# State-space preparation beside a feed-forward stage: 24 operations from VectorE to GpSimd, the rest spread over more pieces

### Which function is being tuned?

```python
def swiglu(x, w1, w3, w2):
    return (jax.nn.silu(x @ w1) * (x @ w3)) @ w2

def s5_mixer(x, w_in, lam_re, lam_im, log_dt, b_re, b_im, c_re, c_im, d_skip, w_glu):
    ...
    lam = lax.complex(lam_re.astype(f32), lam_im.astype(f32))
    dt = jnp.exp(log_dt.astype(f32))[:, None]
    a_bar = jnp.exp(lam * dt)
    b_bar = ((a_bar - 1.0) / lam)[..., None] * lax.complex(b_re.astype(f32), b_im.astype(f32))
    c = lax.complex(c_re.astype(f32), c_im.astype(f32))
    steps = jnp.arange(1, CHUNK + 1, dtype=f32)[:, None, None]
    a_pow = jnp.exp((lam * dt)[None] * steps)
    ...
```

### What was edited?

The six operations for `b_bar` and the eighteen for the powers times `c` go to a new function on GpSimd, as eight complex half products of three operations each. It begins when the coefficients are there (after piece 22) and stops after half of its work until ScalarE has written all of the masked copies (piece 39). The inputs of `b_bar` lie in other places, so that GpSimd finds them undisturbed, and a temporary of its own lies in `spare`. VectorE's other operations of the preparation are dealt out over more pieces: the reciprocal in two halves at pieces 12 and 13, the half products and turns two pieces apart, the last turn at piece 51 instead of 44. ScalarE's exponentials and sines move with them. TensorE and ScalarE wait for GpSimd's 24th operation before they use its results, ScalarE at the end of the stage.

```diff
-            if s == 8:
-                dve_link(v, v.reciprocal(kk_, kk_))
+            if s in (12, 13):
+                part = slice(NP2 // 2 * (s - 12), NP2 // 2 * (s - 11))
+                dve_link(v, v.reciprocal(kk_[:, part], kk_[:, part]))
...
-            if s == 17:
-                v.tensor_tensor(bbar_r, b1_re[:, :, :], st1(rho), ALU.mult)
-            if s == 18:
-                dve_link(v, v.tensor_tensor(m1[:, :, :], b1_im[:, :, :], st1(sn), ALU.mult))
-            if s == 19:
-                dve_link(v, v.tensor_tensor(bbar_r, bbar_r, m1[:, :, :], ALU.subtract))
-                v.tensor_tensor(bbar_i, b1_re[:, :, :], st1(sn), ALU.mult)
-            if s == 20:
-                dve_link(v, v.tensor_tensor(m1[:, :, :], b1_im[:, :, :], st1(rho), ALU.mult))
-            if s == 21:
-                dve_link(v, v.tensor_tensor(bbar_i, bbar_i, m1[:, :, :], ALU.add))
             if s == 22:
+                v.tensor_tensor(sn, sn, kk_, ALU.mult).then_inc(sem("s5_args"), 1)
+            if s == 23:
+                v.wait_ge(sem("s5_args"), 3)
                 half_product(v, br_[:, :, :], b2_re[:, :, :], rows2(rho), b2_im[:, :, :], rows2(sn), m2[:, :, :], ALU.subtract)
-            if s == 23:
+            if s == 24:
                 half_product(v, bi_[:, :, :], b2_re[:, :, :], rows2(sn), b2_im[:, :, :], rows2(rho), m2[:, :, :], ALU.add)
...
-            for i, at_ in enumerate((25, 29, 33)):
+            for i, at_ in enumerate((26, 30, 34)):
...
-                if s == at_ + 1:
+                if s == at_ + 2:
                     half_product(v, n_i[:, :, :], p_r[:, :, :], rows2(ai), p_i[:, :, :], rows2(ar), m2[:, :, :], ALU.add)
...
-            if 45 <= s < 45 + 6 * (STEP - 1):
-                j, part = divmod(s - 45, 6)
-                p_r, p_i, n_r, n_i = y_re[j], y_im[j], y_re[j + 1], y_im[j + 1]
...
-                if part == 0:
-                    if j == 1:
-                        v.wait_ge(sem("s5_masked"), 16)
-                    v.tensor_tensor(n_r, p_r, st1(ar), ALU.mult)
-                if part == 1:
-                    dve_link(v, v.tensor_tensor(tmp, p_i, st1(ai), ALU.mult))
-                if part == 2:
-                    dve_link(v, v.tensor_tensor(n_r, n_r, tmp, ALU.add))
...
-            if s == 37:
+            if s == 39:
                 square()
-            if s in (38, 39):
-                turn(16, 0, 16, s - 38)
-            if s == 40:
+            if s in (40, 42):
+                turn(16, 0, 16, (s - 40) // 2)
+            if s == 44:
                 square()
             for i in range(4):
-                if s == 41 + i:
+                if s == 45 + 2 * i:
                     turn(32, 16 * (i // 2), 16 * (i // 2) + 16, i % 2)
+
+        POWERS = 6
+
+        def ffn_gpsimd(g):
+
+            def by_pair(t):
+                return bc(t[:, DC * S5_STATE:NP2], 2, 32)
+
+            def product(o, a_1, b_1, a_2, b_2, op, n):
+
+                g.tensor_tensor(o, a_1, b_1, ALU.mult).then_inc(sem("s5_pool"), 1)
+                g.tensor_tensor(pool_tmp, a_2, b_2, ALU.mult).then_inc(sem("s5_pool"), 1)
+                g.wait_ge(sem("s5_pool"), n + 2)
+                g.tensor_tensor(o, o, pool_tmp, op).then_inc(sem("s5_pool"), 1)
+                g.wait_ge(sem("s5_pool"), n + 3)
+
+            g.wait_ge(sem("s5_loaded"), 16 * LOADS_S5)
+            g.wait_ge(sem("s5_args"), 3)
+            product(bbar_r, b1_re, by_pair(rho), b1_im, by_pair(sn), ALU.subtract, 0)
+            product(bbar_i, b1_re, by_pair(sn), b1_im, by_pair(rho), ALU.add, 3)
+            for j in range(STEP - 1):
+                if j == 1:
+                    g.wait_ge(sem("s5_masked"), 16)
+                product(y_re[j + 1], y_re[j], by_pair(ar), y_im[j], by_pair(ai), ALU.add, POWERS * (j + 1))
+                product(y_im[j + 1], y_im[j], by_pair(ar), y_re[j], by_pair(ai), ALU.subtract, POWERS * (j + 1) + 3)
```

More of the change, by code:

```diff
@@ L1144, in program @@
         t1 = spare[:, 3 * D:3 * D + NP2]
-        cc_ = Carver(work, s5_phase_at, s5_phase_at + 2 * PAIRS * NSTEP)
-        b1_re, b1_im, m1 = cc_(PAIRS, 32), cc_(PAIRS, 32), cc_(PAIRS, 32)
+        b1_re, b1_im = y_re[1], y_im[1]
+        pool_tmp = spare[:, 0:D].rearrange("p (a b) -> p a b", a=PAIRS)
         cc_ = Carver(work, y_at + 4 * D, y_at + 2 * STEP * D)
@@ L1260, in ffn_scalar @@
                     act.activation(ff_hh[:, f % 3, :], ff_silu[f % 2], ACT.Copy).then_inc(sem("ffn_hh"), 1)
-                if s == 3:
+                if s == 5:
                     act.wait_ge(sem("s5_loaded"), 16 * LOADS_S5)
                     act.activation(dt, dt, ACT.Exp).then_inc(sem("s5_polar"), 1)
-                for i, at_ in enumerate((26, 29, 33, 37)):
+                for i, at_ in enumerate((26, 30, 34, 38)):
                     if at_ <= s < at_ + 2:
@@ L1272, in ffn_scalar @@
                                            scale=half_mask[:, g2:g2 + 1]).then_inc(sem("s5_masked"), 1)
-                if s == 6:
+                if s == 7:
                     act.wait_ge(sem("s5_args"), 1)
                     act.activation(rho, lr, ACT.Exp).then_inc(sem("s5_polar"), 1)
-                if s == 8:
+                if s == 11:
                     act.wait_ge(sem("s5_args"), 2)
@@ L1280, in ffn_scalar @@
             assert FF_PIECES % 3 == 0
+            act.wait_ge(sem("s5_pool"), POWERS * STEP)
             for p in range(3):
@@ L1344, in st1 @@
                 return bc(t[:, st], 2, 32)
-            if s == 4:
+            if s == 5:
                 v.wait_ge(sem("s5_polar"), 1)
@@ L1349, in s5_prepare @@
                 dve_link(v, v.tensor_tensor(th, lam_im, dt, ALU.mult))
-            if s == 5:
+            if s == 6:
                 dve_link(v, v.tensor_scalar(kk_, th, 1.0 / TWO_PI, MAGIC, ALU.mult, ALU.add))
                 dve_link(v, v.tensor_scalar(kk_, kk_, MAGIC, None, ALU.subtract))
+            if s == 7:
                 dve_link(v, v.scalar_tensor_tensor(th, kk_, -C1, th, ALU.mult, ALU.add))
-            if s == 6:
+            if s == 8:
                 dve_link(v, v.scalar_tensor_tensor(th, kk_, -C2, th, ALU.mult, ALU.add))
                 dve_link(v, v.scalar_tensor_tensor(th, kk_, -C3, th, ALU.mult, ALU.add))
+            if s == 9:
                 v.tensor_scalar(th, th, PI_LO, -PI_LO, ALU.min, ALU.max).then_inc(sem("s5_args"), 1)
-            if s == 7:
+            if s == 10:
                 dve_link(v, v.tensor_tensor(kk_, lam_re, lam_re, ALU.mult))
                 dve_link(v, v.tensor_tensor(t1, lam_im, lam_im, ALU.mult))
+            if s == 11:
                 dve_link(v, v.tensor_tensor(kk_, kk_, t1, ALU.add))
-            if s == 8:
-                dve_link(v, v.reciprocal(kk_, kk_))
-            if s == 10:
                 v.tensor_scalar(y_im[0], y_im[0], -1.0, None, ALU.mult)
-            if s == 11:
+            if s in (12, 13):
+                part = slice(NP2 // 2 * (s - 12), NP2 // 2 * (s - 11))
+                dve_link(v, v.reciprocal(kk_[:, part], kk_[:, part]))
+            if s == 14:
                 v.wait_ge(sem("s5_polar"), 4)
@@ L1369, in s5_prepare @@
                 dve_link(v, v.tensor_scalar(t0, t0, -2.0, 1.0, ALU.mult, ALU.add))
-            if s == 12:
+            if s == 15:
                 dve_link(v, v.tensor_tensor(t1[:, st], t0[:, st], t0[:, st], ALU.mult))
@@ L1375, in s5_prepare @@
                 dve_link(v, v.tensor_scalar(rot_i, t1[:, st], 2.0, None, ALU.mult))
-            if s == 13:
+            if s == 16:
                 v.tensor_tensor(ar, rho, t0, ALU.mult)
                 v.tensor_tensor(ai, rho, sn, ALU.mult)
+            if s == 17:
                 dve_link(v, v.tensor_tensor(decay4, rho[:, st], rho[:, st], ALU.mult))
@@ L1385, in s5_prepare @@
                 dve_link(v, v.tensor_tensor(decay4, decay4, decay4, ALU.mult))
-            if s == 14:
+            if s == 18:
                 dve_link(v, v.tensor_scalar(t0, ar, 1.0, None, ALU.subtract))
-                v.tensor_tensor(rho, t0, lam_re, ALU.mult)
+                dve_link(v, v.tensor_tensor(rho, t0, lam_re, ALU.mult))
+            if s == 19:
                 dve_link(v, v.tensor_tensor(t1, ai, lam_im, ALU.mult))
-            if s == 15:
                 dve_link(v, v.tensor_tensor(rho, rho, t1, ALU.add))
-                v.tensor_tensor(sn, ai, lam_re, ALU.mult)
+            if s == 20:
+                dve_link(v, v.tensor_tensor(sn, ai, lam_re, ALU.mult))
@@ L1393, in s5_prepare @@
                 dve_link(v, v.tensor_tensor(t1, t0, lam_im, ALU.mult))
-            if s == 16:
+            if s == 21:
                 dve_link(v, v.tensor_tensor(sn, sn, t1, ALU.subtract))
-                v.tensor_tensor(rho, rho, kk_, ALU.mult)
-                dve_link(v, v.tensor_tensor(sn, sn, kk_, ALU.mult))
-            if s == 17:
-                v.tensor_tensor(bbar_r, b1_re[:, :, :], st1(rho), ALU.mult)
-            if s == 18:
```

(40 more changed lines are left out.)

### Where does the old version spend its time?

The page is one execution under the profiler, slowest core; times in us unless marked ns, Lnnn a source line. Parts: engine busy times, 40 slices in busy tenths (PEclk is TensorE's granted clock), DMA queues, the critical chain, the costliest instruction groups (busy, mean ns, idle before and its releaser), DMA issues.

```text
span 1594.4 us, 24680 instructions
## 1 busy us (share of the span) xinstructions
PE 1512.3 (95%) x10582; PEld 1133.8 (71%) x10582; DVE 1019.2 (64%) x1448; ACT 696.1 (44%) x915; POOL 32.7 (2%) x29
## 2 busy tenths in 40 slices
PE   7999899999998999999999998999999999999986
PEld 7988778988997888888888887986434434443435
DVE  5776778999868688888889987785121121212127
ACT  5673335454433467767677675353101101110114
POOL 0000100000020000000000001000000000000001
PEclk9999999999999989999999999999999999999998
DMA  9431044344631459889989898378999999999981
GB/s 345 159 145 56 1 181 170 120 159 163 266 109 60 159 185 353 332 325 348 351 333 343 317 357 318 126 310 363 424 427 428 427 428 428 427 427 426 428 363 40
DMA packets 37843, 443.47 MB, mean 278 GB/s; under 512 B 5600, under 2 KB 6112, under 8 KB 10464
## 3 DMA queue, kind: packets, MB, share of 16 engines
q1 hardware_dynamic: 36576, 438.35, 68.9%
q10 hardware_dynamic: 1152, 3.46, 0.6%
HBM read 440.75 MB, written 1.05 MB: 277 GB/s over the span
## 4 chain that ended last, share of the span: by engine, by line
PE 70%; DVE 15%; DMA 9%; ACT 3%; issue 2%; SPq 0%; PEldq 0%; ACTq 0%; PEld 0%; DVEq 0%
PE psum L231 69%; DMA sb_ring<-moe_wide 4%; DVE sb_split L2002 3%; DMA sb_spare<-moe_up 3%; DVE sb_ring_r L1303 2%; ACT sb_split L1996 1%; DVE sb_work L2713 1%; DMA sb_ring<-ffn_wide 1%; DMA sb_lnp<-ln_rows 1%; PE psum L2509 1%; DVE sb_work L1333 0%; DVE sb_ring_r L508 0%; DMA sb_work<-b_im 0%; DVE sb_work L1332 0%; DVE sb_work L1331 0%
## 5 line engine op out<-in xcount | busy, mean ns | idle before, releaser
L2002 DVE TENSOR_TENSOR sb_split<-sb_ring,sb_split 128x2048 fp32r<-128x2048 f32 (+1 forms) x144 | 301.1, 2110 | 49.5 <-ACT sb_split L1996 48.6
L231 PE MATMUL psum<-sb_work 64*64 64x64 f32 (+11 forms) x3392 | 285.9, 334 | 18.5 <-DVE sb_work L2713 7.8
L1996 ACT ACTIVATE sb_split<-sb_ring 128x2048 fp32r<-128x2048 f32 (+1 forms) x144 | 253.0, 1774 | 98.0 <-PE psum L231 49.9
L231 PE MATMUL psum<-sb_split 128*128 128x512 f32 (+1 forms) x912 | 269.1, 384 | 1.3 <-DVE sb_split L2316 1.2
L231 PEld LDWEIGHTS psum<-sb_work 128*64 128x64 f32 (+4 forms) x3392 | 148.6, 143 | 140.2 <-issue 119.9
L231 PE MATMUL psum<-sb_split,sb_lnp_r 128*128 128x512 f32 (+1 forms) x768 | 230.4, 374 | 1.4 <-DVE sb_split L2285 1.4
L231 PEld LDWEIGHTS psum<-sb_split 128*128 128x128 f32 x912 | 169.7, 188 | 32.8 <-DVE sb_split L2316 2.9
L231 PEld LDWEIGHTS psum<-sb_split,sb_lnp_r 128*128 128x128 f32 x768 | 142.7, 188 | 21.8 <-DVE sb_split L2285 1.6
L231 PE MATMUL psum<-sb_xT_r,sb_ring_r 128*128 128x256 f32 x512 | 144.2, 283 | 0.0
L2711 DVE TENSOR_TENSOR sb_work<-sb_work,psum 128x512 f32<-128x512 f32 x16 | 11.0, 689 | 168.6 <-ACT sb_work L2623 168.6
L2623 ACT ACTIVATE sb_work<-psum 128x512 f32<-128x512 f32 x16 | 9.6, 598 | 237.1 <-PE psum L231 237.1
(11 more groups left out here) (467 smaller groups left out, 2676.3 us busy)
## 6 DMA issues: line engine op xcount, KB each, us to landing
sb_ring<-moe_wide SPq DMA_DIRECT2D x48, 2048.0 KB, 8.9
sb_work<-moe_up SPq DMA_DIRECT2D x33, 2048.0 KB, 25.3
sb_ring<-w_dense SPq DMA_DIRECT2D x23, 2048.0 KB, 8.8
sb_ring<-moe_last SPq DMA_DIRECT2D x24, 1536.0 KB, 8.5
sb_ring<-moe_up SPq DMA_DIRECT2D x18, 2048.0 KB, 25.4
sb_work<-moe_down SPq DMA_DIRECT2D x17, 2048.0 KB, 24.5
sb_ring<-ffn_wide SPq DMA_DIRECT2D x12, 2048.0 KB, 7.9
sb_ring<-moe_down SPq DMA_DIRECT2D x9, 2048.0 KB, 25.6
```

The lines of the kernel that those rows point to most:

```text
L231: return nc.tensor.matmul(o, lhsT, rhs, start=start, stop=stop, **kw)
L1996: act.activation(wh[half_home(e, i)][:, 0:half_size(i)], half_raw(e, i), ACT.Copy).then_inc(sem("m1_high"), 1)
L2002: v.tensor_tensor(wl[home][:, 0:half_size(i)], half_raw(e, i), wh[home][:, 0:half_size(i)].bitcast(F32), ALU.subtract).then_inc(sem("m1_sp ...
```

### How fast was the old version?

| what | value |
|---|---|
| median of three runs | 1593.59 us (1592.81 to 1600.65) |
| span of the profiled execution | 1594.4 us |
| TensorE busy over the span | 1512.3 us (95%) |
| VectorE busy over the span | 1019.2 us (64%) |
| GpSimd busy over the span | 32.7 us (2%) |
| feed-forward stage, about | 228 to 428 us |
| TensorE, VectorE busy in 252 to 262 us | 7.42 and 9.80 of 10.00 us |
| TensorE, VectorE busy in 346 to 360 us | 13.32 and 13.30 of 14.00 us |
| TensorE, VectorE busy in 374 to 428 us | 54.00 and 48.87 of 54.00 us (398 matmuls) |
| the remainder of a piece (L1303, VectorE), mean | 1222 ns, 66 times |
| reciprocal of 128x544 (L1363, VectorE) | 3547 ns, once |

### What did the forecast say?

In the feed-forward stage TensorE was taken to wait for VectorE's remainders, and to bound the last quarter itself. Terms: 48 - 18 + 3 = 33 us more; predicted 1624 us, between 1594 and 1642.

### Did it help?

The kernel now needs 2.0% more time.

The kernel became slower: 1631.74 us (median of six runs, 1621.53 to 1636.62) against 1596.29 us (1592.81 to 1602.42). The two medians lie 35 us apart; the ratio of the runs is estimated at 1.0201, with a 95% interval of 1.0177 to 1.0226, which makes some 32 us. The prediction was 1624 us, between 1594 and 1642. The profiled execution took 1625.16 us, its span is 1623.4 us.

A forecast was written before the change was run, and what follows sets the result against it.

The forecast's parts named there:

- the two engines alternate: Feed-forward stage: VectorE operations with two SBUF inputs and GpSimd's run one after the other; seen as 1.78 beside 2.13 us.
- the bursts come near pieces 23 to 25 and 39 to 41 and that TensorE loses 24 us in each, 48 us in all: Feed-forward stage: each GpSimd burst adds about 28 us to VectorE's 8 us; TensorE has some 4 us in hand.
- The price of 2.368 us: Time of one moved operation on GpSimd, read from the profile before; 24 of them were put at 57 us.
- 18 of 20 us of TensorE's old waits come back, less 3 us: Feed-forward stage: of 5.6 + 14.1 us waiting for VectorE's remainder, 18 us return; 3 us are added back, some waits staying.
- The sum, 33 us more: Whole kernel: 48 us lost in the bursts, 18 us of waits regained, 3 us added, so 33 us slower.
- the operations might overlap after all and bring 1581 us: Rival: GpSimd slips into VectorE's pauses, some 12 of 20 us come back; faster by over 0.5% was given 0.13.
- The spread of VectorE's own work over more pieces, counted with the relief: Feed-forward stage: reciprocal of 3.5 us and other clusters cut smaller; with 29 us off VectorE, 18 us of waits return.

### Why was the prediction right, and where its terms were off?

The kernel became 2.0% slower because GpSimd's operations and VectorE's took turns. An operation of VectorE with both inputs in SBUF and one of GpSimd that reads SBUF don't overlap: in the trace after the change each waits until the other has ended. In the stage that the change acts in, VectorE makes the remainders that TensorE multiplies, and before the change it was busy for 179 of the stage's 197.5 us. Taking 24 operations (29 us of its time) away from it gave it two stretches of 30 us in which most of its two-input operations took 1.8 to 3.4 us instead of 0.2 to 1.2 us. TensorE's idle time in the stage went from 8.4 to 33.7 us, and as many matmuls kept it busy for 7.7 us more, at a mean granted clock of 0.93 instead of 0.99.

Three runs show that this is the cause. With the same number of operations on GpSimd made of memsets, which write but read nothing in SBUF (the products are left out), the kernel took 1592.35 us, 0.4% less than before the change. With the 24 operations on VectorE and 24 reading operations on GpSimd added, whose results nobody uses, it took 1647.26 us, and 1597.3 us without those. With GpSimd's operations cut to half of their length (half of the products is left out) it took 1606.87 us.

Point by point:

- That the two engines alternate, read from a few operations near the end of the kernel before: right. The Trainium skill (SBUF — State Buffer, Who interferes with whom) states that a two-input VectorE operation contends with a GpSimd operation that reads SBUF, and not with one that only writes it; both halves of that agree with the runs here: the remainder took 1.22 us beside a memset and up to 3.39 us beside an operation that reads.
- That the bursts come near pieces 23 to 25 and 39 to 41 and that TensorE loses 24 us in each, 48 us in all: right in kind, too large. The bursts met the remainders 23 to 26 and 40 to 42, counted from 0. A burst was put at 12 x 2.3 + 8 = 36 us and measured 30 us. The price of 2.368 us came from an operation with other operands. The first two steps of a product, the multiplications, took 1.92 us where nothing held them up; a turn with an operation of VectorE that needs 0.6 to 0.7 us itself took 2.3 us beside these and 2.7 to 2.8 us beside the third, their sum or difference, so that a GpSimd operation cost VectorE 1.7 to 2.2 us. With 30 us the same working gives 36 us for both bursts. The stage lost 37.9 us (230.6 us, against 192.7 us with GpSimd writing only): 28.0 us of TensorE's idle time, and 9.9 us in which it was busy longer at a mean granted clock of 0.93 against 0.99, for which the prediction has no term. So that these two sums agree is in part luck too. The added readers, with two full inputs, took 2.8 to 2.9 us a turn (bursts of 33.9 and 34.7 us) and cost the stage 48.4 us.
- That 18 of 20 us of TensorE's old waits come back, less 3 us: too large, by a misreading. The 20 us are the waits of TensorE and of its weight load added, and each of TensorE's eleven waits, 5.6 us in all, is counted in both. TensorE stood idle for only 8.4 us of the stage, so 18 us of waiting were not there to come back. Freed of the 24 operations and nearly undisturbed, the stage shrank by 4.8 us and the kernel by 7 us; TensorE's idle time fell to 5.7 us, part of it behind transfers of the next weights.
- The sum, 33 us more, holds by luck, because these two errors cancel: one term is 10 us too large, and so is the gain that was taken off it. The stage's 33.1 us are 37.9 - 4.8, and the ratio makes 32 us of the kernel. The forecast is also not quite its own sum: 33 us on 1593.59 us make 1626.6 us and not 1624 us, and no reason is given for the difference.
- That the operations might overlap after all and bring 1581 us: it didn't happen, and with GpSimd only writing, where just some copies and what stood behind them still waited, the kernel came to 1592.35 us.
- The spread of VectorE's own work over more pieces, counted with the relief, was worth nothing by itself: 1597.3 us against 1597.55 us.

### What carries over to other kernels?

Before elementwise work goes from VectorE to GpSimd, look at whether VectorE is itself near its limit there with two-input SBUF operations: if so, each operation moved takes its GpSimd length (1.7 to 2.2 us here) out of VectorE's time instead of its own (1.2 us). A few rows in which both engines run at once, anywhere in the trace, show whether they overlap. And before waits are counted as gain, hold them against the idle time of the engine that is to gain: here the rows of TensorE and of its weight load promised 20 us, and TensorE had been idle for 8.4 us.

### What did the runs show of the hardware?

- VectorE's copies of 128x32, with a single SBUF input, wait too, and beside memsets as well: 1.83 us after the change and 2.64 us beside a GpSimd memset of 128x3072, against 0.14 to 0.21 us where GpSimd was idle; the remainder behind the latter took 2.54 us. The Trainium skill (SBUF — State Buffer, Who interferes with whom) names copies among the operations that can take the shared pair of ports; the trace agrees.
- The engines took turns one operation at a time: the first nine operations of VectorE with two SBUF inputs in the first burst each waited for one operation of GpSimd, and none for two. So VectorE's short operations pay the most for their length: the remainder of the hidden rows, 0.42 us alone, took 2.13 us. An operation of VectorE with one input in PSUM kept its 0.42 us throughout.
- TensorE's granted clock fell to a mean of 0.79 in the stretches in which it waited for VectorE, and to 0.70 with the added readers (300 to 340 us); between the bursts it was back at 1.00. After the change it was at 0.50, the lower level, from 312 to 316 us, after 4 us without a matmul.
